# Conv taps in the weight ring, and all later modulation panels inside branch B

## The diff under test

The taps leave their own tensor and buffers. They become panels 12, 13 and 14 of the weight stream, placed side by side in slots 4 to 6, and the spreading reads slices of that one tile. The modulation panels of blocks 2 and 3 leave the places before and after the convolution; branch B now has six panels for each pair of column blocks, two of its own and four of one modulation block, which run after units 3, 5, 7 and 9 of the pair. The gate rows made from block 2 move from units 2 and 4 of branch B to units 12 and 14. The stream has 89 panels instead of 86.

```diff
-N_GLU, N_V, N_ADA2, N_ADA3, N_U, N_A, N_B, N_O = 0, 8, 12, 16, 20, 24, 32, 48
+N_GLU, N_V, N_TAP, N_U, N_A, N_B, N_O = 0, 8, 12, 15, 19, 27, 51
...
-    TAPS = [at(f"taps{i}", [128, 8, 48], BF16, OFF_S + 12288 + i * 768) for i in range(3)]
+    TAPS = at("taps", [128, 128, 48], BF16, WOFF + (N_TAP % NRING) * 4096)
...
-        ada_block(6, 2)
...
             else:
-                e.wait_ge(v_ada, 3)
+                e.wait_ge(a_v, NTT)
...
-        ada_block(7, 3)
...
-            if br == 1 and u in (2, 4):
-                gate_row(0, u // 2 - 1)
-            if br == 1 and u % 10 == 9:
-                for i in range(2):
-                    n = N_B + 4 * pair + 2 + i
-                    q = 2 * pair + i
-                    e.wait_ge(d_w[n % NRING], d_w_at(n))
-                    ada_panel(q // 4, 4 + q // 4, q % 4, cols(n))
+            if br == 1 and u in (12, 14):
+                gate_row(0, u // 2 - 6)
+            if br == 1 and u % 10 in (3, 5, 7, 9):
+                i = (u % 10 - 3) // 2
+                n = N_B + 6 * pair + 2 + i
+                if i == 0 and pair >= 2:
+                    e.wait_ge(v_ada, 1 + pair)
+                e.wait_ge(d_w[n % NRING], d_w_at(n))
+                ada_panel(pair % 2, 2 + pair, i, cols(n))
...
         def spread(ic):
-            e.wait_ge(d_taps[ic % 3], 16 * (ic // 3 + 1))
             if ic == 0:
+                for n in range(N_TAP, N_U):
+                    e.wait_ge(d_w[n % NRING], d_w_at(n))
...
-            src = TAPS[ic % 3].rearrange("p g (b q) -> p (g b) q", b=3)
+            src = TAPS[:, 8 * ic:8 * ic + 8, :].rearrange("p g (b q) -> p (g b) q", b=3)
...
-            elif m < N_ADA2:
+            elif m < N_TAP:
                 e.wait_ge(pe_v, NTT)
             elif m < N_U:
-                e.wait_ge(pe_ad, 8 + m - N_ADA2 + 1)
+                e.wait_ge(v_tw, 16)
+                e.wait_ge(a_tw, 16)
...
-                pair, r = divmod(m - N_B, 4)
+                pair, r = divmod(m - N_B, 6)
                 if r < 2:
                     e.wait_ge(pe_g if r == 0 else pe_l, NG + 10 * (pair + 1))
                 else:
-                    e.wait_ge(pe_ad, 16 + 2 * pair + r - 1)
+                    e.wait_ge(pe_ad, 8 + 4 * pair + r - 1)
...
-            if i == 10:
-                e.wait_ge(v_cvo, 2)
-                for ic in range(3):
-                    load_taps(ic)
-        for n in range(16, 24):
-            free(n)
-            load(n)
-        for ic in range(3, 16):
-            e.wait_ge(v_tw, ic - 2)
-            e.wait_ge(a_tw, ic - 2)
-            load_taps(ic)
-        for n in range(24, 31):
+        for n in range(16, 26):
             free(n)
             load(n)
```

More of the change, by code:

```diff
@@ L49 @@
 OUT_PANEL = [(h, 4 * i, min(4, NJ - 4 * i)) for h in range(2) for i in range(3)]
-N_GLU, N_V, N_ADA2, N_ADA3, N_U, N_A, N_B, N_O = 0, 8, 12, 16, 20, 24, 32, 48
-N_IN = [52, 69]
-N_OUT = [63, 80]
-NPANEL = 86
+N_GLU, N_V, N_TAP, N_U, N_A, N_B, N_O = 0, 8, 12, 15, 19, 27, 51
+N_IN = [55, 72]
+N_OUT = [66, 83]
+NPANEL = 89
 class Tick:
@@ L106, in build @@
     hist = din("hist", [128, 128, 2, 16])
-    taps = din("taps", [128, 128, 48])
     wst = din("wst", [2, 128, 4, 128])
@@ L253, in build @@
     d_w = [sem(f"d_w{i}") for i in range(NRING)]
-    d_taps = [sem(f"d_taps{i}") for i in range(3)]; d_hist = sem("d_hist")
+    d_hist = sem("d_hist")
     d_xg = [sem(f"d_xg{i}") for i in range(KC)]
@@ L447, in pe_program @@
             ins.then_inc(pe_v, 1)
-        def ada_block(bk, blk):
-            for i in range(4):
-                n = N_ADA2 + (blk - 2) * 4 + i
-                e.wait_ge(d_w[n % NRING], d_w_at(n))
-                ada_panel(bk, blk, i, cols(n))
-        ada_block(6, 2)
         e.wait_ge(d_hist, 16)
@@ L514, in pe_program @@
                 e.wait_ge(v_u, u - 3)
-            elif u == 1:
-                e.wait_ge(v_ada, 4)
             elif u >= 2:
@@ L551, in pe_program @@
             t, nt = TB[st]
-            ng = N_A + 2 * pair if br == 0 else N_B + 4 * pair
+            ng = N_A + 2 * pair if br == 0 else N_B + 6 * pair
             nl = ng + 1
@@ L1056, in dve_program @@
         v_rows(16)
-        ada(2, 6)
         e.wait_ge(v_nb, NTT)
@@ L1078, in dve_program @@
             mix_bias(kind)
-        ada(3, 7)
         for u in range(NG):
@@ L1149, in dve_program @@
                     e.wait_ge(pe_lt, 33)
[L1150 to L1153, removed]
+                if u in (10, 20, 30, 39):
+                    blk = 2 + (u + 1) // 10 - 1
+                    ada(blk, blk % 2)
+                if u in (11, 13, 15):
+                    gate_row(0, u // 2 - 5)
         def n2rc(tt):
@@ L1233, in load @@
                     w = 512 * OUT_PANEL[n - first][2]
-            e.dma_start(out=WR[n % NRING][:, 0:w], in_=wp[n][:, 0:w]).then_inc(d_w[n % NRING], 16)
+            dst = WR[n % NRING][:, 0:w]
+            if N_TAP <= n < N_U:
+                dst = TAPS.rearrange("p g t -> p (g t)")[:, 2048 * (n - N_TAP):2048 * (n - N_TAP) + 2048]
+            e.dma_start(out=dst, in_=wp[n][:, 0:w]).then_inc(d_w[n % NRING], 16)
         def free(n):
@@ L1248, in free @@
             elif m < N_B:
-                e.wait_ge(pe_g if m % 2 == 0 else pe_l, 10 * ((m - N_A) // 2 + 1))
+                e.wait_ge(pe_g if (m - N_A) % 2 == 0 else pe_l, 10 * ((m - N_A) // 2 + 1))
             elif m < N_O:
-                pair, r = divmod(m - N_B, 4)
+                pair, r = divmod(m - N_B, 6)
                 if r < 2:
@@ L1319, in pool_program @@
             load(n)
-        def load_taps(ic):
-            e.dma_start(out=TAPS[ic % 3], in_=taps[:, 8 * ic:8 * ic + 8, :]).then_inc(d_taps[ic % 3], 16)
         for i in range(NTT):
@@ L1344, in pool_program @@
         e.tensor_tensor(out=rsc, in0=var1[:, 0:NTT], in1=negh, op=ALU.pow).then_inc(p_rsc, 1)
-        for n in range(31, NPANEL):
+        for n in range(26, NPANEL):
             free(n)
@@ L1447, in _weights @@
         put(N_GLU + 2 * pair + 1, col(w_in, 2 * D + c0))
-        put(N_ADA2 + pair, col(w_ada, 2 * D + c0))
-        put(N_ADA3 + pair, col(w_ada, 3 * D + c0))
         put(N_U + pair, col(w_in, c0))
@@ L1452, in _weights @@
         put(N_A + 2 * pair + 1, col(w_pa, c0))
[L1453 to L1457, removed]
+        put(N_B + 6 * pair, col(w_in, 5 * D + c0))
+        put(N_B + 6 * pair + 1, col(w_pb, c0))
+        for i in range(4):
+            put(N_B + 6 * pair + 2 + i, col(w_ada, (2 + pair) * D + i * 256))
         h, kh = divmod(pair, 2)
@@ L1481, in _weights @@
     tp = np.where(ok[..., None], conv_w[np.clip(k, 0, 30)], np.float32(0))
-    taps = tp.reshape(16, 48, 128, 8).transpose(3, 0, 2, 1).reshape(128, 128, 48)
+    taps = tp.reshape(16, 48, 128, 8).transpose(3, 0, 2, 1).reshape(128, 6144)
+    for i in range(3):
+        put(N_TAP + i, taps[:, 2048 * i:2048 * (i + 1)])
     return {
-        "vecs": vecs, "rows": np.stack([bv, bv, bs, bs]), "taps": taps, "wst": wst,
+        "vecs": vecs, "rows": np.stack([bv, bv, bs, bs]), "wst": wst,
         "ln_v_g": f(inputs["ln_v_g"]).reshape(1, D), "ln_v_b": f(inputs["ln_v_b"]).reshape(1, D),
```

## The program it belongs to

```python
mod = silu(c) @ w_ada + b_ada
sh1, sc1, gt1, sh2, sc2, gt2 = split(mod, 6)
h = rmsnorm(x, g_norm1) * (1 + sc1) + sh1
proj = h @ w_in + b_in                     # u, v | GLU pair | gates gA, gB
u, v = split(gelu(z));  v = layernorm(v)
a  = spatial_gating(u, v, w_s, b_s) @ w_pa + b_pa
glu = ga * sigmoid(gb)
cv = causal_depthwise_conv(glu, cache, conv_w) + conv_b      # width 31
bb = silu(layernorm(cv)) @ w_pb + b_pb
x = x + gt1 * ((sigmoid(gA) * a + sigmoid(gB) * bb) @ w_o)
h = rmsnorm(x, g_norm2) * (1 + sc2) + sh2
x = x + gt2 * ((silu(gate) * up) @ w_ffn_out)                # gate, up = h @ w_ffn_in
y = rmsnorm(x, g_final)
```

## The kernel as it stood

| | before |
|---|---|
| median of 3 runs | 1263.68 us |
| profiled execution, its own time | 1263.91 us |
| its span on the slowest core | 1262.9 us |
| granted TensorE clock, mean of that core | 0.977 |
| TensorE matmul busy | 1151.5 us (91%) |
| TensorE waiting for ScalarE's `tw`, in all, and the longest | 29.8 us, 25.8 us |
| matmuls that read `tw`, first to last start | 269.2 to 339.2 us |
| a weight panel from issue to landing, median of all | 9.1 us |

### One profiled run, no edit

One profiled execution on the slowest core, in us unless ns is written; L12 is line 12 of the kernel. 1 busy time (PEld: TensorE's weight loads), 2 busy tenths in 40 slices (PEclk: granted clock), 3 DMA queues, 4 the chain that ended last, 5 costly groups with the idle time before them and its releaser, 6 DMA issues.

```text
span 1262.9 us, 19336 instructions; the slowest of 8 cores (1252.8 to 1262.9 us)
## 1 busy us (share of the span) xinstructions
PE 1151.5 (91%) x7058; PEld 629.1 (50%) x7058; DVE 588.3 (47%) x981; ACT 384.8 (30%) x628; POOL 103.6 (8%) x198
## 2 busy tenths in 40 slices
PE   0499999973999999989999889999999999999997
PEld 0356453343755555545554446555544455555443
DVE  0355334743999745434445563321235521212577
ACT  1254222234733365542124554111100011111232
POOL 2121003430100100000000000000000000000000
PEclk9899999996999999999999899999999999999999
DMA  9992819436241111163337103311110062210123
GB/s 172 234 193 53 201 26 231 91 54 104 43 83 29 18 34 35 35 167 67 68 68 168 50 4 64 51 35 30 32 32 1 1 117 38 43 34 13 67 108 125
DMA packets 45602, 95.25 MB, mean 75 GB/s; under 512 B 21796, under 2 KB 25124, under 8 KB 44840
## 3 DMA queue, kind: packets, MB, share of 16 engines
q0 software_dynamic: 15408, 51.39, 24.3%
q1 hardware_dynamic: 28952, 37.92, 10.0%
q10 hardware_dynamic: 1152, 4.72, 1.0%
HBM read 129.80 MB, written 17.04 MB: 116 GB/s over the span
## 4 chain that ended last, share of the span: by engine, by line
PE 83%; DVE 7%; DMA 5%; issue 3%; ACT 1%; POOL 1%; SPq 0%; DVEq 0%; ACTq 0%; POOLq 0%
PE ps L353 73%; PE ps L446 5%; PE ps L350 4%; DMA brf<-rows 3%; DMA taps<-taps 2%; DVE ps L887 1%; DVE st L991 1%; PE ps L441 1%; DVE ps L884 1%; DVE cvt L884 1%; DVE X L884 1%; DVE nB L884 1%; DVE tw L1043 0%; ACT sqj L698 0%; ACT xnb L698 0%
## 5 line engine op out<-in xcount | busy, mean ns | idle before, releaser
L353 PE MATMUL ps<-h,W 128*128 128x384 bf16 (+1 forms) x1760 | 325.4, 348 | 2.8 <-DVE X L884 2.8
L353 PE MATMUL ps<-hT,W 128*128 128x384 bf16 (+1 forms) x1600 | 319.4, 350 | 2.5 <-DVE hT L890 2.5
L353 PEld LDWEIGHTS ps<-h,W 128*128 128x128 bf16 x1760 | 172.3, 98 | 153.8 <-issue 4.1
L353 PEld LDWEIGHTS ps<-hT,W 128*128 128x128 bf16 x1600 | 155.4, 98 | 131.9 <-issue 8.9
L884 DVE TENSOR_TENSOR act<-ps,sg 128x384 bf16<-128x384 f32 (+1 forms) x110 | 67.2, 611 | 252.7 <-PE ps L353 247.1
L698 ACT ACTIVATE sg<-ps 128x384 f32<-128x384 f32 (+1 forms) x110 | 58.7, 533 | 340.8 <-PE ps L353 340.8
L353 PE MATMUL ps<-W,act 128*128 128x512 bf16 x748 | 161.8, 379 | 0.0
L353 PEld LDWEIGHTS ps<-W,act 128*128 128x128 bf16 x748 | 73.2, 98 | 88.0
L1234 POOL DMA_DIRECT2D W<-wp x86 | 46.7, 552 | 753.0 <-PE ps L353 752.7
L884 DVE TENSOR_TENSOR ps<-ps,GT 128x1024 f32<-128x1024 f32 x51 | 62.8, 1232 | 78.7 <-PE ps L353 78.7
L698 ACT ACTIVATE sgt<-ps,vecT 128x384 bf16<-128x384 f32 (+1 forms) x80 | 49.4, 623 | 158.1 <-PE ps L353 129.5
(11 more groups left out here) (104 smaller groups left out, 966.7 us busy)
## 6 DMA issues: line engine op xcount, KB each, us to landing
W<-wp POOLq DMA_DIRECT2D x82, 512.0 KB, 9.1
xin<-xc SPq DMA_DIRECT2D x17, 512.0 KB, 14.0
X<-xc SPq DMA_DIRECT2D x17, 512.0 KB, 16.3
y<-X SPq DMA_DIRECT2D x17, 512.0 KB, 2.6
xg<-stg ACTq DMA_DIRECT2D x8, 576.0 KB, 9.2
x<-xg SPq DMA_DIRECT2D x8, 576.0 KB, 7.8
adaw<-wada POOLq DMA_DIRECT2D x4, 1024.0 KB, 23.0
taps<-taps POOLq DMA_DIRECT2D x16, 96.0 KB, 2.7
```

What stands on the lines that cost most here:

```text
L353: return e.matmul(out, lhsT=lhsT, rhs=rhs, start=k == 0, stop=k == last)
```

## Expected

The prediction took the convolution's steps to be set by spreading and eviction, and branch B by TensorE. Its terms, 1263.7 - 25.4 - 1 - 1 + 3.6, gave 1239.9; it predicted 1240 us, range 1232 to 1248.

## Timing with the edit

Run time stayed within half a per cent, down by 0.35%.

The changed kernel takes 1259.95 us (median of 20 runs), the kernel before 1264.15 us in the runs beside it: a ratio of 0.9965, 95% interval 0.9958 to 0.9971. The change is 0.35% faster, not 1.9%. (A few runs in a disturbed state are left out of the ratios, but count in the medians.)

A forecast was written before the change was run, and what follows sets the result against it.

The forecast's parts named there:

- The taps' wait: Convolution: the fourth taps load, queued behind eight weight panels, no longer delays TensorE's restart; minus 25.4 us.
- the slow restart: Convolution: TensorE's restart at a low clock after the idle time goes too; worth about 1 us.
- The modulation blocks: Two blocks moved into branch B: plus 3.6 us there, nothing gained from the first's old place, about 1 us from the second's.
- the 1 us ahead of u: Taking the second modulation block out of a stretch where the chain runs on TensorE gives about 1 us.
- the check of the ring: Branch B: six panels instead of four should just fit a pair's about 29 us, a microsecond or two at risk.
- The worst case: Branch B: each of three pairs waits 17.7 us for its first modulation panel's late slot; time near 1293 us.
- The clock: Rival set for the experiments: denser TensorE work is granted less clock; projection stays 87 us or more; no chance given.
- The X loads: Rival set for the experiments: projection waits because X loads share DMA engines; holding them back returns nearly 10 us; no chance given.

## Review

### Why the prediction was wrong

**The main cause.** The forecast was 1240 us, 24 us less; measured were 1259.95 against 1264.15. The gain was made in the convolution and mostly given back 340 us later, in the output projection, which got 12.5 us longer (79.85 to 92.35 us, median of the cores). Four of the eight ring slots now carry modulation panels through branch B's last pair, so two of the projection's four weight panels had to follow that pair's own weights into their slots. They were issued only when the branch ended, and landed 15.21 us later in the chain. Before, all four had been issued a pair, about 30 us, earlier. With that order mended, by moving two modulation panels to the end of branch A so that the last pair has two instead of four, TensorE waited for no panel, the projection took 81.15 us and the kernel 1244.2 us.

**The taps' wait: right in mechanism, 5.5 us too large in size.** The prediction took away the wait for the fourth taps load, 25.4 us, and about 1 us for the slow restart behind it. The convolution became 20.9 us shorter. The missing 5.5 us are a store of 16 KB that runs beside weight panels. Panels were in flight before as well, and two such stores took 11.1 us in the median there, but the pause hid them. With four panels held back until the convolution's last tap tile was spread, the store took 1.9 us in the median, VectorE's 4.93 us wait was gone, the convolution took 43.1 us, a gain of 26.3 us where the prediction had summed up 26.4, and the kernel took 1254.2 us.

**The modulation blocks: right.** The prediction charged 3.6 us in branch B for the 128 matmuls moved there and gave 1 us back ahead of u, plus 2.6 net. From the convolution's last matmul to the projection's first the changed kernel takes 2.35 us more. By GpSimd's issue times the last pair of branch B took 31.04 us instead of 30.22 (655.65 - 624.61 and 670.54 - 640.32), which makes about 3.3 us for four pairs; the 1 us ahead of u was not measured by itself.

**The step that failed** was the check of the ring. It asked whether six panels fit into a pair of branch B, in time and in slots, and they do: no wait of TensorE for a weight panel lies inside branch B. It stopped at the end of the branch. A ring's order reaches eight panels further: the question was also what the panels behind the modulation, the output projection's, now have to wait for. The sum had no term for the output projection; it measured plus 12.5 us. The worst case that the prediction named was of the right kind, panels that land late, but it put them inside branch B, at 17.7 us for each of three pairs; the wait came once, behind the branch, and was 9.9 us on the slowest core.

**The clock is not the main cause, but it adds to the wait.** If denser work had cost TensorE its clock, the projection would have stayed long once its panels came earlier; it took 81.15 us, and the mean granted clock of that run's slowest core was 0.986, against 0.978 in the changed kernel and 0.977 before. The waits themselves bring a slow restart. On core 1 of the changed kernel TensorE worked 2.97 us of the ten in which it first waited; in the next ten, which hold the end of the waits, the granted clock was 0.57 of full speed, near the lower of its two levels (1.2 of 2.4 GHz), and in the ten after them 1.00:

```profile
654.50:664.50 10.00, 2.97 (x11) 1.13 (x12) 0.00 (x0) 0.00 (x0) 1.05 (x2) 0.75 1.02 233
664.50:674.50 10.00, 7.33 (x21) 2.54 (x20) 2.46 (x2) 1.71 (x3) 0.00 (x0) 0.57 1.02 220
674.50:684.50 10.00, 10.00 (x48) 4.52 (x47) 7.37 (x8) 6.01 (x10) 0.00 (x0) 1.00 1.04 244
```

The whole projection on core 1: the kernel before, the changed one, and the changed one with both slot orders mended:

```profile
673.40:754.70 81.30, 73.27 (x360) 39.21 (x360) 48.69 (x59) 44.41 (x72) 0.03 (x1) 0.94 0.32 81
654.50:749.00 94.50, 76.77 (x359) 39.93 (x360) 48.71 (x59) 44.59 (x72) 1.05 (x2) 0.87 0.35 81
644.60:727.90 83.30, 75.30 (x359) 39.95 (x360) 48.70 (x59) 44.48 (x72) 0.00 (x0) 0.92 0.31 76
```

(Columns: window, its length, busy us of TensorE's matmuls and weight loads, VectorE, ScalarE and GpSimd, then granted clock, DMA share, GB/s.) In the changed kernel the stage is 13.2 us longer there. TensorE's waits for panels are 9.7 us of it, and its busy time for the same matmuls, at a clock of 0.87 instead of 0.94, is 3.5 us of it.

**The X loads are part of the cost, not its cause.** Nine loads of X, 512 KB each, start at the same moment. Held back until the panels had landed, they let the kernel run in 1253.32 us, 6.6 us less, with the panel's piece of the chain down from 15.21 to 9.74 us. But TensorE still waited 3.48 us and the projection still took 87.25 us; with the slots free earlier and the X loads left alone, TensorE waited for no panel.

**With both orders mended** the kernel took 1239.73 us, where the forecast stood at 1240. That it agrees so closely is partly luck. The convolution's gain, 26.3 us, is the forecast's term; but from there to the projection the mended kernel took 334.7 us, 0.5 more than before the change where 2.6 were forecast, and its projection took 83.25 us, 3.4 more than before where nothing was forecast. On core 1 the granted clock in that projection was 0.92, against 0.94 before, and TensorE's busy time 75.30 us against 73.27; so part of the 3.4 us may be clock that the denser work costs, which no run set apart.

### What to carry to other kernels

When panels are added to an in-order ring, follow the order until one full turn behind the last added panel: list for each later panel whose slot it takes, and when that one is last used. A stall in the middle of a kernel also hides transfers that go on behind it; before crediting its removal in full, look at which small transfers with short buffers run in the same stretch, and what shares the DMA engines with them. A gain far upstream is only a gain once each later stage still finds its data landed.

### What the runs showed of the hardware

Loads of one queue can delay a small store of another a good deal: the 16 KB store from SyncE's queue took 9.74 us in the chain beside 512 KB panels issued by GpSimd, and 1.9 us in the median with those panels held back. A panel took 15.21 us in the chain beside nine X loads of SyncE's queue, and, by chance the same figure as the store's, 9.74 us with those loads held back. The Trainium skill, page "DMA: Bandwidth & Descriptors", section "Issuing engines are not separate DMA queues", says that transfers from different issuing engines run on the same 16 DMA engines and interleave. The trace agrees, with these four times.
